# Encoder trunk on eight cores: the first FFN's first three chunks multiplied together, splits moved, stores over two queues

## The chip, the cores and the metric

The kernel runs on the 8 cores of one Trainium2 chip. Every core computes its own 64 of the 512 tokens; nothing is exchanged between cores. The metric is the device time in microseconds of the slowest core. Engines are called as in the profile: PE (TensorE, matmuls), PEld (its weight loads), DVE (VectorE), ACT (ScalarE), POOL (GpSimd), SP (SyncE, which here only issues DMAs; SPq and ACTq are the DMA issues of SP and ACT).

## The reference

```python
def rmsnorm(x, g):
    y = xf * lax.rsqrt(jnp.mean(xf * xf, axis=-1, keepdims=True) + EPS)
    return y * g
def swiglu(h, w_gate, w_up, w_down):
    return (jax.nn.silu(h @ w_gate) * (h @ w_up)) @ w_down
h = x                                   # 512 tokens x 1024
for layer in range(2):                  # even mixer (A and B), then odd mixer C
    h = h + mixer(rmsnorm(h, mixer_norm[layer]))
    h = h + swiglu(rmsnorm(h, ffn_norm[layer]), w_gate[layer], w_up[layer], w_down[layer])
return rmsnorm(h, final_norm)
```

All is float32. D_FF is 2816, that is 22 tiles of 128. In layer 0 a core needs its own tokens and the window around them (184 tokens, W), since the second mixer attends to them; in layer 1 only its own 64.

## The kernel before

Weights stream in chunks of 512 KB (eight tiles of 128 x 128) through places in SBUF. The list SLOTS orders all chunks: the projections and attention of layer 0, then eo (the output projection, 8 chunks), u0 (44 chunks: gate, gate, up, up for each of 11 pairs of hidden tiles), d0 (22), c (24), oo (8), u1 (44), d1 (22). Every engine walks the same list of slots in its own program, in order; what an engine does in slot s for the chunk of an earlier slot is given by a lag. Semaphores join the engines. All order is thus written out: an instruction that waits holds everything behind it on its engine.

In u0 the products keep nearly full precision by splitting both sides into a high part (fp32r) and a low rest. For the weights, ACT writes the high part and DVE the rest (`split`, L868 on ACT and L1141 on DVE). The parts go to a ring of four buffers, chosen by the chunk's number modulo 4: two in w_hi and w_lo, two in wf_hi and wf_lo, so the split of chunk n waits until chunk n - 4 was multiplied. The slot at which a split stands comes from `_split_slot` (L179): chunk 0 to 3 of u0 at three slots ahead of u0's first slot, then two, one and none. For chunk 2 and 3 ACT also waits until both halves of the attention output o are copied (o_act, o_dve), as wf_hi and wf_lo lie where attention's tiles lay.

For the activations, `residual` adds the banks of eo to x on DVE (L1230), ACT writes x times gain as high part (L922) and squares x (L925), DVE writes the low rest (L1243), two 128-row tiles at a time, j = 0 to 3. POOL adds the four squares to one (L1499). `pair_product` (L505) then does one tile of one chunk: the weight's high part by high and low x (368 columns), and its low part by high x (184). `use` (L667) walks the eight tiles k of one chunk into one PSUM bank, i modulo 8 for chunk i of u0. After chunk 1, `residual_norm` (L526) sums the squares over the partitions by ones into bank 7 (L532), two matmuls. ACT takes the square root (L882), DVE inverts it (L1148), and from then on each pair of hidden tiles is worked off: `gate_lows`, `gate`, `gate_silu`, `gate_scaled` for the gate banks, `up_lows`, `up` for the up banks (b = 4 * (q % 2) + 2), `hidden_high` and `hidden_low`. Chunk 7 waits for the root, as it uses bank 7. In between ACT issues DMAs for the bias and mask of layer 1 (L1091, L1092) and for constants and the final gain (L1094, L1096); POOL combines bias and mask (L1556) once they have landed.

SP loads chunk after chunk (L471); a load waits until the place's chunk before it was split or multiplied. At the end ACT scales the left half of the output rows (fin_act, L1130) and DVE the right half (fin_dve, L1479), and SP stores four pieces of 64 KB, first ACT's two, then DVE's (L491).

Of the kernel before, what the change touches and what calls it, by code (L numbers as in the profile page):

```python
# [26 lines left out]
P = 128  # L27
# [82 lines left out]
RING_FIRST = HILO // 2  # L110
WIDE = [c for c in SPLIT if c >= U0]
# [67 lines left out]
def _split_slot(c):  # L179

    if c < U0:
        return max(SLOT_OF[c] - 2, 0)

    before, n = raw_before(c), WIDE_NO[c]
    after = 0 if before is None else SLOT_OF[before] + 2
    after = max(after, SLOT_OF[WIDE[n - RING]] + 2 if n >= RING else AT["u0", 0] - 3 + n)
    return max(after, SLOT_OF[c] - 3)
# [20 lines left out]
def build(nc, xT, gains, consts, tabK, tabA, tabB, tabBq, lnc, cmask, bias, fin_rows, streams, out):  # L208
    ctx = ExitStack()
    with ctx:  # L210
# [88 lines left out]
        w_early = sb("w_early", [P, CHUNKS_IN[EARLY] * 8 * P])  # L299
# [4 lines left out]
        w_ring2 = sb("w_ring2", [P, CHUNKS_IN[RING2] * 8 * P])  # L304

# [105 lines left out]

        def parts(c):

            a, b = split_cols(c)
            if c >= U0:
                n = WIDE_NO[c] % RING
                if n < RING_FIRST:
                    return w_hi[:, n, :], w_lo[:, n, :]
                return wf_hi[:, n - RING_FIRST, :], wf_lo[:, n - RING_FIRST, :]
            n = SPLIT_NO[c] % HILO  # L420
            cols = slice(n % 2 * 4 * P, n % 2 * 4 * P + b - a)
            return w_hi[:, n // 2, cols], w_lo[:, n // 2, cols]
# [24 lines left out]
        def _(sp):  # L447
# [40 lines left out]
            for a, done in ((0, fin_act), (S // 2, fin_dve)):  # L488
                sp.wait_ge(done, 1)
                for hd in range(2):  # L490
                    sp.dma_start(out[:, hd * S + a:hd * S + a + S // 2], rows[hd * NQ:(hd + 1) * NQ, a:a + S // 2]  # L491
                                 ).then_inc(stored, 16)
# [3 lines left out]
        def _(pe):  # L496
# [29 lines left out]
            def residual_norm(name):  # L526
                n = ("f0", "od").index(name)
                pe.wait_ge(acc_done, 3 * n + 3)
                pe.wait_ge(o_act, 8)
                pe.wait_ge(o_dve, 8)  # L530
                for a in range(2):
                    last = mm(ps[:, 7, 0:W], ones, sq_b[:, 0, a * W:(a + 1) * W], start=(a == 0), stop=(a == 1))  # L532
                last.then_inc(ss_done, 1)
# [132 lines left out]

            def use(phase, i):  # L667
# [69 lines left out]
                elif phase == "u0":  # L737
# [3 lines left out]
                    if part == 2 and q >= 2:  # L741
                        pe.wait_ge(up_done, q - 1)
                    if i == 7:
                        pe.wait_ge(root_done, ROOT_AT["f0"])
                    for k in range(KT):
                        if i == 0:
                            pe.wait_ge(xb_low, k + 1)
                        last = pair_product(ps[:, i % 8, :], tile(c, k), xb0[:, k, :, :], k == 0, k == KT - 1)
# [53 lines left out]
            for s in range(NS):  # L802
# [46 lines left out]
                if SLOTS[s] in (("u0", 1), ("c", 1)):  # L849
                    residual_norm({"u0": "f0", "c": "od"}[SLOTS[s][0]])  # L850
# [13 lines left out]
        def _(act):  # L864
# [3 lines left out]
            def split(c):  # L868
# [4 lines left out]
                if c >= U0 and RING_FIRST <= WIDE_NO[c] < RING:  # L873
                    act.wait_ge(o_act, 8)
                    act.wait_ge(o_dve, 8)
# [63 lines left out]
            def up_lows(q):  # L939
                act.wait_ge(chunk_used, after_chunk("u0", 4 * q + 3))  # L940
                act.wait_ge(gate_sum, q + 1)
                b = 4 * (q % 2) + 2
# [64 lines left out]
            for s in range(NS):  # L1007
# [71 lines left out]
                if phase == "u0" and i % 4 == 1:  # L1079
                    if i == 1:  # L1080
                        root(rms_b[:], 7, W, "f0", DM)
# [48 lines left out]
            copy(rows[:, 0:S // 2], rows[:, 0:S // 2], row_scale).then_inc(fin_act, 1)  # L1130

        @block.vector
        def _(dve):
# [126 lines left out]
            def up(q):  # L1260
# [3 lines left out]
                b = 4 * (q % 2) + 2  # L1264
# [217 lines left out]
        def _(pool):  # L1482
# [9 lines left out]
            def residual(name, j):  # L1492

                n = ("f0", "od").index(name)
                pool.wait_ge(sqb_done, 4 * n + j + 1)
                if j:
                    if j > 1:
                        pool.wait_ge(acc_done, 3 * n + j - 1)
# [24 lines left out]
            for s in range(NS):  # L1523
# [24 lines left out]
                for name, j, bank in residual_groups(s):  # L1548
                    if name == "od":
                        own_scaled(j)  # L1550
                    residual(name, j)
# [151 lines left out]
```

## Time and profile before

| | |
|---|---|
| median of 3 runs | 469.31 us (468.04 to 469.98) |
| profiled execution | 469.53 us |
| its span, slowest core (6) | 467.5 us |
| spans of all cores | 463.9 to 467.5 us |
| PE, DVE, ACT, POOL busy | 437.2, 270.6, 227.2, 62.9 us |
| mean granted clock, core 6 | 0.988 of full speed |
| read from HBM | 105.88 MB, 227 GB/s over the span |

A row of a timeline reads: start in us, duration in us, engine, line, operation, output <- input, partitions x elements, number of instructions merged, and in brackets the engine's idle time before it and what ended it. The programs' names stand without their numbers, so xb also covers xb0. A row of a windows table gives for each engine its busy time and in brackets its instructions, then the granted clock of TensorE, the DMA engines' share and their GB/s.

### The profile page before, as it was taken

To read this page: it belongs to the slowest core of one execution; us is meant where nothing else is said; L and a number is where in the kernel's file an instruction comes from. 1 tells how busy PE (TensorE), PEld (TensorE's weight loads), DVE (VectorE), ACT (ScalarE), POOL (GpSimd) and SP (SyncE) were. 2 spreads that over 40 slices of the span, in tenths; PEclk is the share of its full clock that TensorE was granted. 3 is DMA by queue.
4 is the path that set the end of the run, shared out by engine and by line. 5 is a ranking of instruction groups with operands and counts; after the bars stand their busy time and mean duration, and the time that the engine had idled before them with its cause. 6 is when DMAs were issued, how large, how long until landed. Compare 5 with 4: busy or idle time off the path is not lost.

```text
span 467.5 us, 7342 instructions; the slowest of 8 cores (463.9 to 467.5 us)
## 1 busy us (share of the span) xinstructions
PE 437.2 (94%) x2750; PEld 347.7 (74%) x2750; DVE 270.6 (58%) x446; ACT 227.2 (49%) x405; POOL 62.9 (13%) x69
## 2 busy tenths in 40 slices
PE   2899999998989979999999999999899998999994
PEld 1488877775768959989999999999789983333531
DVE  2868456666553186799988885666757643212101
ACT  3734465746363266566667663555565542301201
POOL 1210412342343020320000000001100000000000
PEclk9999999999999988999999999999999999899999
DMA  8994233110163789999997779976499998999991
GB/s 215 318 256 113 68 96 95 46 45 1 45 166 110 234 240 314 317 347 321 328 295 243 212 248 265 354 211 219 157 307 339 336 341 244 320 347 345 317 323 22
DMA packets 33602, 106.61 MB, mean 228 GB/s; under 512 B 3936, under 2 KB 5728, under 8 KB 33568
## 3 DMA queue, kind: packets, MB, share of 16 engines
q1 hardware_dynamic: 32832, 104.85, 71.4%
q10 hardware_dynamic: 736, 1.31, 0.9%
q8 instruction: 22, 0.36, 0.3%
q14 instruction: 12, 0.10, 0.1%
HBM read 105.88 MB, written 0.26 MB: 227 GB/s over the span
## 4 chain that ended last, share of the span: by engine, by line
PE 79%; DVE 6%; ACT 5%; issue 4%; DMA 2%; POOL 1%; SPq 1%; ACTq 1%; DVEq 0%
PE ps L508 22%; PE ps L664 13%; PE ps L509 10%; PE ps L501 4%; PE ps L502 4%; PE ps L503 4%; PE ps L733 3%; DMA x_all<-in_xT 2%; PE ps L570 2%; PE ps L589 2%; PE ps L770 2%; PE ps L562 2%; ACT w_hi L866 1%; DVE w_lo L1139 1%; PE ps L665 1%
## 5 line engine op out<-in xcount | busy, mean ns | idle before, releaser
L508 PE MATMUL ps<-xb,w_hi 128*128 128x368 f32 x240 | 72.4, 370 | 2.8 <-DVE xb L1243 2.8
L508 PE MATMUL ps<-xb,wf_hi 128*128 128x368 f32 x240 | 69.6, 361 | 1.4 <-DVE wf_lo L1139 0.9
L509 PE MATMUL ps<-xb,w_lo 128*128 128x184 f32 x240 | 60.6, 252 | 0.0
L509 PE MATMUL ps<-xb,wf_lo 128*128 128x184 f32 x240 | 59.2, 247 | 0.0
L508 PEld LDWEIGHTS ps<-xb,w_hi 128*128 128x128 f32 x240 | 46.6, 194 | 4.1 <-DVE xb L1243 2.7
L509 PEld LDWEIGHTS ps<-xb,w_lo 128*128 128x128 f32 x240 | 47.4, 197 | 0.0
L508 PEld LDWEIGHTS ps<-xb,wf_hi 128*128 128x128 f32 x240 | 45.1, 188 | 2.1 <-DVE wf_lo L1139 1.4
L509 PEld LDWEIGHTS ps<-xb,wf_lo 128*128 128x128 f32 x240 | 45.9, 191 | 0.0
L1139 DVE TENSOR_TENSOR w_lo<-w_raw,w_hi 128x512 fp32r<-128x512 f32 (+2 forms) x37 | 34.6, 941 | 16.7 <-ACT w_hi L866 16.6
L866 ACT ACTIVATE w_hi<-w_raw 128x512 fp32r<-128x512 f32 (+2 forms) x37 | 27.1, 740 | 10.6 <-PE ps L503 3.5
L501 PE MATMUL ps<-xn_hi,w_hi 128*128 128x512 f32 (+1 forms) x48 | 21.9, 455 | 11.1 <-DVE xn_lo L1338 10.9
L1139 DVE TENSOR_TENSOR wf_lo<-w_early,wf_hi 128x1024 fp32r<-128x1024 f32 x22 | 28.2, 1290 | 4.5 <-ACT wf_hi L866 4.5
L1490 POOL TENSOR_TENSOR p<-p,small 128x512 f32<-128x512 f32 x24 | 25.7, 1080 | 34.2 <-DVE small L1164 34.2
L1139 DVE TENSOR_TENSOR w_lo<-w_early,w_hi 128x1024 fp32r<-128x1024 f32 x21 | 25.6, 1222 | 7.6 <-ACT w_hi L866 7.6
L508 PE MATMUL ps<-h,w_hi 128*128 128x368 f32 x96 | 27.6, 359 | 0.3 <-DVE w_lo L1139 0.3
L866 ACT ACTIVATE wf_hi<-w_early 128x1024 fp32r<-128x1024 f32 x22 | 22.9, 1050 | 2.7 <-PE ps L509 2.4
L509 PE MATMUL ps<-h,w_lo 128*128 128x184 f32 x96 | 23.7, 247 | 0.0
L866 ACT ACTIVATE w_hi<-w_early 128x1024 fp32r<-128x1024 f32 x21 | 22.0, 1051 | 2.7 <-PE ps L509 2.2
L508 PE MATMUL ps<-h,wf_hi 128*128 128x368 f32 x80 | 22.9, 358 | 0.2 <-DVE wf_lo L1139 0.2
L733 PEld LDWEIGHTS ps<-o,w_raw 128*128 128x128 f32 x128 | 20.1, 190 | 3.9 <-issue 3.9
L501 PEld LDWEIGHTS ps<-xn_hi,w_hi 128*128 128x128 f32 (+1 forms) x48 | 8.8, 184 | 18.6 <-issue 12.6
L733 PE MATMUL ps<-o,w_raw 128*128 128x184 f32 x128 | 21.4, 320 | 1.3 <-issue 0.7
(265 smaller groups left out, 991.2 us busy)
## 6 DMA issues: line engine op xcount, KB each, us to landing
w_early<-in_w_u SPq DMA_DIRECT2D x36, 512.0 KB, 13.9
w_early<-in_w_d SPq DMA_DIRECT2D x24, 512.0 KB, 11.7
w_raw<-in_w_u SPq DMA_DIRECT2D x19, 512.0 KB, 9.5
w_early<-in_w_c SPq DMA_DIRECT2D x12, 512.0 KB, 6.5
w_raw<-in_w_d SPq DMA_DIRECT2D x11, 512.0 KB, 7.6
w_late<-in_w_u SPq DMA_DIRECT2D x10, 512.0 KB, 17.7
w_raw<-in_w_B SPq DMA_DIRECT2D x16, 256.0 KB, 3.1
w_raw<-in_w_eo SPq DMA_DIRECT2D x8, 512.0 KB, 5.2
```

Of the source, the lines that this page charges most:

```text
L501: mm(dst, lhs[0], rhs[0], start=first, stop=False, **kw)
L502: mm(dst, lhs[0], rhs[1], start=False, stop=False, **kw)
L503: return mm(dst, lhs[1], rhs[0], start=False, stop=final, **kw)
L508: mm(halves(dst[:, 0:2 * n], n), lhs[0], pair, start=first, stop=False, skip_group_check=True)
L509: return mm(dst[:, 0:n], lhs[1], pair[:, 0, :], start=False, stop=final, skip_group_check=True)
L562: last = mm(dst, qB[:, buf, Q_LO[r]:Q_LO[r] + P], kB[:, buf, :], start=True, stop=True)
L570: last = nc.tensor.transpose(ps[:, PTB + t % 2, k * P:(k + 1) * P], p[:, t % 4, k * P:(k + 1) * P], ident)
L664: mm(ps[0:NQ, bank, 0:n], lhs, w[:, 0:n], start=first, stop=final)
L733: last = mm(ps[:, m // 2, (m % 2) * W:(m % 2 + 1) * W], raw_tile(c, j), o[:, k, :], start=(k == 0 and m % 2 == 0), stop=(k == 7), skip_gro ...
L866: return nc.scalar.activation(out, in_, ACT.Copy, scale=scale)
L1139: return tt(out, full, high.bitcast(F32), sub)
L1490: tt(pu, pu, rden[:, t:t + 1].to_broadcast([P, n]), mul).then_inc(norm_done, 1)
```

## The change

- Chunks 0, 1 and 2 of u0 are multiplied together (`first_chunks`): for each tile k of x, the three chunks' products of this tile, into banks 0, 1 and 6. It waits at its start for the split of chunk 2.
- TensorE sums the squares: after every second tile, two matmuls by ones from that pair's squares into bank 5, eight in all instead of two. POOL's three adds for this norm go.
- Banks: chunks 2 and 3 use banks 6 and 7 (`feed_bank`), the norm bank 5. Chunk 5 instead of 7 waits for the root, and chunk 6 now waits for the first `up`.
- The splits of chunks 0 to 3 stand one slot sooner: four, three, two and one slots ahead of u0's first. That of chunk 3 so comes ahead of the residual instead of behind it.
- wf_hi and wf_lo (with w_ring2, which later takes their place) lie below w_early instead of above it; the splits of chunks 2 and 3 wait for the last use of xq, kA and qA instead of o.
- ACT issues the stores of the half it scaled, behind a wait for its own scaling; SP those of DVE's half.

```diff
+TOGETHER = 3
...
-    after = max(after, SLOT_OF[WIDE[n - RING]] + 2 if n >= RING else AT["u0", 0] - 3 + n)
-    return max(after, SLOT_OF[c] - 3)
+    after = max(after, SLOT_OF[WIDE[n - RING]] + 2 if n >= RING else AT["u0", 0] - 4 + n)
+    return max(after, SLOT_OF[c] - 3) if n >= RING else after
...
+        def feed_bank(i):
+
+            return i + 4 if i in (2, 3) else i % 8
...
-            for a, done in ((0, fin_act), (S // 2, fin_dve)):
-                sp.wait_ge(done, 1)
-                for hd in range(2):
-                    sp.dma_start(out[:, hd * S + a:hd * S + a + S // 2], rows[hd * NQ:(hd + 1) * NQ, a:a + S // 2]
-                                 ).then_inc(stored, 16)
+            sp.wait_ge(fin_dve, 1)
+            for hd in range(2):
+                sp.dma_start(out[:, hd * S + S // 2:(hd + 1) * S], rows[hd * NQ:(hd + 1) * NQ, S // 2:S]).then_inc(stored, 16)
...
+            def first_chunks(c):
+
+                pe.wait_ge(w_lo_ready, SPLIT_NO[c + TOGETHER - 1] + 1)
+                for k in range(KT):
+                    pe.wait_ge(xb_low, k + 1)
+                    for n in range(TOGETHER):
+                        last = pair_product(ps[:, feed_bank(n), :], tile(c + n, k), xb0[:, k, :, :], k == 0, k == KT - 1)
+                        if k == KT - 1:
+                            last.then_inc(chunk_used, 1)
+                    if k % 2 == 1:
+                        pe.wait_ge(sqb_done, k // 2 + 1)
+                        for a in range(2):
+                            last = mm(ps[:, 5, 0:W], ones, sq_b[:, k // 2, a * W:(a + 1) * W], start=(k == 1 and a == 0),
+                                      stop=(k == KT - 1 and a == 1))
+                last.then_inc(ss_done, 1)
...
-                    if part == 2 and q >= 2:
-                        pe.wait_ge(up_done, q - 1)
-                    if i == 7:
+                    if part == 2 and q:
+                        pe.wait_ge(up_done, max(q - 1, 1))
+                    if i == 5:
                         pe.wait_ge(root_done, ROOT_AT["f0"])
+                    if i == 0:
+                        first_chunks(c)
+                    if i < TOGETHER:
+                        return
...
-                    act.wait_ge(o_act, 8)
-                    act.wait_ge(o_dve, 8)
+                    act.wait_ge(chunk_used, after_chunk("B", 15))
+                    act.wait_ge(score_done, 3 * RANK["A", 3] + 3)
...
-                b = 4 * (q % 2) + 2
+                b = feed_bank(4 * q + 2)
...
-                        root(rms_b[:], 7, W, "f0", DM)
+                        root(rms_b[:], 5, W, "f0", DM)
...
             copy(rows[:, 0:S // 2], rows[:, 0:S // 2], row_scale).then_inc(fin_act, 1)
+            act.wait_ge(fin_act, 1)
+            for hd in range(2):
+                act.dma_start(out[:, hd * S:hd * S + S // 2], rows[hd * NQ:(hd + 1) * NQ, 0:S // 2]).then_inc(stored, 16)
...
                 for name, j, bank in residual_groups(s):
                     if name == "od":
                         own_scaled(j)
-                    residual(name, j)
+                        residual(name, j)
```

## Rows read from the trace of the kernel before

**Rows 1.** Core table: span of a core and its mean granted clock.

```profile
core 6: 467.5 us, clock 0.988
```

**Rows 2.** Timeline of PE, core 6, at the seam from eo to u0.

```profile
170.45 0.41 PE L508 MATMUL ps<-xb,w_hi 128*128 128x368 f32 x1 [1.20 <-DVE xb L1243]
...
180.17 0.81 PE L532 MATMUL ps<-sq_b,cst 128*128 128x184 f32 x4
180.69 0.46 PE L508 MATMUL ps<-xb,wf_hi 128*128 128x368 f32 x1
...
189.75 0.36 PE L508 MATMUL ps<-xb,wf_hi 128*128 128x368 f32 x1
```

**Rows 3.** Windows of 1 us: core 6 at the seam, core 7 at 394.

```profile
172.00:173.00 1.00, 0.30 (x2) 0.08 (x1) 1.00 (x3) 1.00 (x5) 0.86 (x2) 0.93 0.86 225
173.00:174.00 1.00, 0.83 (x2) 0.50 (x2) 1.00 (x1) 1.00 (x4) 0.90 (x1) 0.50 1.02 328
...
179.00:180.00 1.00, 1.00 (x7) 1.00 (x6) 0.03 (x1) 0.07 (x1) 0.00 (x0) 0.66 1.01 344
...
394.00:395.00 1.00, 0.52 (x4) 0.42 (x4) 0.41 (x2) 0.23 (x1) 0.00 (x0) 1.00 1.00 299
395.00:396.00 1.00, 0.15 (x4) 0.07 (x3) 0.97 (x3) 0.00 (x0) 0.00 (x0) 1.00 1.06 234
```

**Rows 4.** Timeline of POOL, core 6, at the seam.

```profile
171.82 3.19 POOL L1499 TENSOR_TENSOR sq_b<-sq_b 128x368 f32<-128x368 f32 x3 [17.24 <-ACT sq_b L925]
```

**Rows 5.** Timeline of DVE, core 6, same stretch.

```profile
168.83 0.99 DVE L1230 TENSOR_TENSOR x_res<-ps,x_res 128x368 f32<-128x368 f32 x2
...
172.10 3.44 DVE L1243 SCALAR_TENSOR_TENSOR xb<-x_res,gain,xb 128x184 fp32r<-128x184 f32 x4
...
187.34 0.53 DVE L1265 TENSOR_TENSOR hid<-ps,by_low 128x368 f32<-128x368 f32 x1
...
200.25 2.00 DVE L1139 TENSOR_TENSOR wf_lo<-w_early,wf_hi 128x1024 fp32r<-128x1024 f32 x1
```

**Rows 6.** Timeline of ACT, core 6, same stretch.

```profile
166.49 1.06 ACT L866 ACTIVATE wf_hi<-w_raw 128x1024 fp32r<-128x1024 f32 x1 [0.21 <-DVE o L1353]
...
176.72 1.06 ACT L866 ACTIVATE w_hi<-w_raw 128x1024 fp32r<-128x1024 f32 x1 [1.94 <-PE ps L509]
177.79 1.28 ACT L882 ACT_TABLE_LOAD   x1
181.02 0.41 ACT L882 ACTIVATE rms_b<-ps,gain 128x184 f32<-128x184 f32 x1 [1.95 <-PE ps L532]
...
182.78 1.28 ACT L937 ACT_TABLE_LOAD   x1
...
184.07 0.51 ACT L937 ACTIVATE gated<-gated 128x368 f32<-128x368 f32 x1
...
188.86 2.04 ACTq L1096 DMA_DIRECT2D o<-in_fin_rows  x2
191.00 1.06 ACT L866 ACTIVATE w_hi<-w_top 128x1024 fp32r<-128x1024 f32 x1 [2.00 <-issue]
```

**Rows 7.** What PE waited for, core 6, 176 to 210: total us, times, longest.

```profile
PE ps L508 <- DVE wf_lo L1139: 0.9, 2, 0.7
```

**Rows 8.** SP's issue of u0's chunk 3; DMA issues of eo, page part 6.

```profile
158.68 0.33 SPq L471 DMA_DIRECT2D w_raw<-in_w_u  x1
...
w_raw<-in_w_eo SPq DMA_DIRECT2D x8, 512.0 KB, 5.2
```

**Rows 9.** The last 5 us, core 6: ACT's scaling, stores, line L491.

```profile
462.69 0.51 ACT L866 ACTIVATE rows<-rows,small 128x256 f32<-128x256 f32 x1 [0.23 <-DVE small L1148]
463.23 2.45 SPq L491 DMA_DIRECT2D out_y<-rows  x4
...
L491 SPq DMA_DIRECT2D out_y<-rows x4: 532/595/597, 463.2 to 465.1; - x4
...
DMA to landing us min/median/max: 2.0/2.0/2.1
```

More of the change, by code:

```diff
@@ L298, in build @@
         xo = o[:].rearrange("p k w -> p (k w)")[:, S:2 * S].rearrange("p (k n) -> p k n", n=NQ)
-        w_early = sb("w_early", [P, CHUNKS_IN[EARLY] * 8 * P])
         second_ring = ExitStack()
@@ L304, in build @@
         w_ring2 = sb("w_ring2", [P, CHUNKS_IN[RING2] * 8 * P])
+        w_early = sb("w_early", [P, CHUNKS_IN[EARLY] * 8 * P])
         ffn0 = ExitStack()
@@ L524, in first_norm, with residual_norm @@
                 mm(ps[:, 3, :], ones, sq[:, 0, :], start=True, stop=True).then_inc(ss_done, 1)
-            def residual_norm(name):
-                n = ("f0", "od").index(name)
-                pe.wait_ge(acc_done, 3 * n + 3)
+            def residual_norm():
+                pe.wait_ge(acc_done, 3)
                 pe.wait_ge(o_act, 8)
@@ L740, in use @@
                         pe.wait_ge(gate_sum, q - 1)
-                    if part == 2 and q >= 2:
-                        pe.wait_ge(up_done, q - 1)
-                    if i == 7:
+                    if part == 2 and q:
+                        pe.wait_ge(up_done, max(q - 1, 1))
+                    if i == 5:
                         pe.wait_ge(root_done, ROOT_AT["f0"])
+                    if i == 0:
+                        first_chunks(c)
+                    if i < TOGETHER:
+                        return
                     for k in range(KT):
-                        if i == 0:
-                            pe.wait_ge(xb_low, k + 1)
-                        last = pair_product(ps[:, i % 8, :], tile(c, k), xb0[:, k, :, :], k == 0, k == KT - 1)
+                        last = pair_product(ps[:, feed_bank(i), :], tile(c, k), xb0[:, k, :, :], k == 0, k == KT - 1)
                 elif phase == "d0":
@@ L848, in _ @@
                     first_norm()
-                if SLOTS[s] in (("u0", 1), ("c", 1)):
-                    residual_norm({"u0": "f0", "c": "od"}[SLOTS[s][0]])
+                if SLOTS[s] == ("c", 1):
+                    residual_norm()
                 if SLOTS[s] == ("u1", 3):
@@ L1263, in up @@
                     dve.wait_ge(h_done, q)
-                b = 4 * (q % 2) + 2
+                b = feed_bank(4 * q + 2)
                 tt(hid[:], ps[:, b:b + 2, 0:W], by_low[:], add).then_inc(up_done, 1)
@@ L1492, in residual @@
             def residual(name, j):
-                n = ("f0", "od").index(name)
-                pool.wait_ge(sqb_done, 4 * n + j + 1)
+                pool.wait_ge(sqb_done, 4 + j + 1)
                 if j:
                     if j > 1:
-                        pool.wait_ge(acc_done, 3 * n + j - 1)
+                        pool.wait_ge(acc_done, j - 1)
                     tt(sq_b[:, 0, :], sq_b[:, 0, :], sq_b[:, j, :], add).then_inc(acc_done, 1)
```

## The prediction

> **What bounds the kernel now.** I read five views, in this order. The *core table* has core 6 last, at 467.5 us [rows 1]; the page and all rows but one view are of this core. The change touches two places, so I went to the chain of waits and the timelines at these two: the seam between the first output projection (eo) and the first FFN's gate and up products (u0), at 165 to 205 us, and the last 5 us. Behind the seam TensorE is busy without a gap until the next seam, so a microsecond won before 205 us should reach the end; in the second FFN the transfers run at full share, but they start when the TensorE frees their places, so they move with it.
>
> At the seam the reader should see three things. First, *TensorE*: its first product starts at 170.45 after 1.20 us of idle time, the sum of squares for the norm at 180.17, chunk 2 at 180.69 and chunk 6 at 189.75 [rows 2]. Four chunks thus take 9.06 us, 2.265 each, and one of their eight pair products 0.283 us. Chunks 0 and 1 took 9.7 us between them, partly waiting for the low halves of x, partly at a granted clock of 0.50, the lower level of 1.2 GHz, that TensorE fell to at 172.9, after a second of its waits in a row; it lasts 6.7 us [rows 3]. Second, *VectorE*: the last four low halves take 3.44 us, 0.86 each [rows 5], while GpSimd adds squares from 171.82 on [rows 4]. Third, *ScalarE*, from the square root on: root, a gate copy, a split, a table load, SiLU at 184.07, two DMA issues, splits, and, behind two more issues of 2.04 us, the split of chunk 8 at 191.00 [rows 6]. VectorE works off what this leaves and ends the split of chunk 11 at 202.25 [rows 5]. TensorE *waits* for splits twice there, 0.9 us [rows 7]. So on core 6 the time at which chunk 11 starts is set by the root at 181.02 and the chain behind it, not by TensorE, which had been early. This decides the forecast.
>
> **The change, part by part.**
>
> *Two splits move ahead of the residual.* Split 2 now ends ScalarE's wait for VectorE's copy of o; in its place split 3 runs there. VectorE's first residual add at 168.83 stood right behind split 2, whose ScalarE half began at 166.49 with 0.21 us of waiting for that copy [rows 5, 6]. Split 3 drops this wait, so the add and the first product come 0.2 us sooner: 170.25. What is queued behind a late chunk 3 is now the whole residual; its load was issued at 158.68 and loads of this size landed in 5.2 us [rows 8], 163.9, while it is wanted at 166.3 (166.49 less the 0.21). Cost nothing, with 2.4 us in hand.
>
> *GpSimd's three adds go, TensorE sums instead.* With GpSimd off, I take VectorE's last four lows at the pace of the first ones, but price it at nothing: three chunks a tile make TensorE ask for low half 7 only after 21 products and three sums.
>
> *Tile by tile.* 24 products by 0.283 are 6.8 us. One sum took from 180.17 to 180.69, 0.52 us [rows 2]; four make 2.1. The three that are new cost 1.56 us of TensorE, maybe 0.1 us more each for the switch back. 170.25 + 8.9 = 179.15 at full clock. Before, chunk 2 ended at 182.95, so TensorE is 3.8 us ahead. Most of this comes from filling its waits and from not falling to the low clock.
>
> *Root.* Split 4 stands ahead of the root on ScalarE and reuses chunk 0's parts. Chunk 0 now ends late: after 21 products and three sums its last begins, 170.25 + 5.94 + 1.56 = 177.75, and ends by 178.2. Split 4 then takes from 176.72 to 177.79, 1.07 us, and the table load 1.28 [rows 6]: 178.25 + 1.07 + 1.28 = 180.6. The sums (179.15 and 0.3 to arrive) are no longer waited for. Root 181.02 to 180.6: **0.4 us** gained of the 3.8. Bounds: 0.1 (each switch 0.1 us, no head start) and 0.6. For the new limit the load's price matters: in the trace SiLU follows its load of 182.78 at 184.07, so a load costs 1.28 [rows 6]. The Trainium skill (ScalarE: Activation LUTs, What ACT_TABLE_LOAD costs) adds a drain of about 1.38 us to every switch; by it the root would stand at 182.0. The trace shows no such drain, and the sum goes by the row.
>
> *The new bank wait.* The up products of chunks 2 and 3 lie in banks 6 and 7, so chunk 6 waits until VectorE has read them. TensorE would be there at 179.15 + 3 x 2.265 = 185.95. The read is at 187.34 [rows 5] and takes 0.53; 0.4 sooner it ends at 187.5. TensorE stands for 1.5 us; nobody but chunk 6 is queued behind. This gives back part of the 3.8, and the splits of chunks 8 to 11 take the rest: chunk 11 starts when its split ends, 202.25 - 0.4. The price of bank wait on top of that is nothing. For it to cost, VectorE would have to be 4 us late. On cores whose TensorE never waited for splits the gain may be larger, but they end earlier anyway.
>
> *The output.* Four stores were issued by one queue from 463.23 on, 2.45 us for all, the last at 465.1, and landed 2.0 us behind their issue [rows 9]. Now SP issues two, no later than at 463.23, and ScalarE two from the end of its own half, 462.69 + 0.51 = 463.2. The last issue starts one slot, 0.63 us, after the first, at 463.86, instead of three: **1.25 us** sooner. Nothing is queued behind ScalarE's two. The nearest rows for an issue on ScalarE's queue are 2.04 us for two, beside full transfers [rows 6]: by them 0.85 us would be left. With the transfers at rest I take 1.2; bounds 0 and 1.3. The Trainium skill (DMA: Bandwidth & Descriptors, Rules for kernel authors) says that spreading DMAs over queues brings no bandwidth since they share engines, and saves only issue time; issue time is what the rows show here, so it would change the sum by little.
>
> *The ring's second half elsewhere* only drops waits; its new place is written from 163 us on, when its old users are long done. Priced at nothing.
>
> Sum: 0.4 + 1.2 = 1.6 us. The profiled execution took 469.53 for a span of 467.5; it becomes 467.9. That run stands 0.22 over the median of those shown, 469.31. **Forecast 467.7 us**, -0.34%. Its own range is 466.2 to 469.2: the two bounds (0.1 to 1.9 us) and about 0.4 us each way for which core is last and whether it meets a low clock in the second FFN, as core 6 did.
>
> **Rivals.**
>
> *TensorE, not the chain, sets 202 us.* For: on core 7 no split was waited for at all, and an engine's lead of 3.8 us is real. Against: 0.9 us of waiting already on core 6 [rows 7]. It would give 3.8 + 1.2 = 5.0 us: 464.3. Chance 0.14, mostly since the DMA issues in ScalarE's chain vary from core to core and could be shorter.
>
> *The clock stays low at the seam.* The idle 1.2 us ahead of the first product remains, and the bank wait adds 1.5. If the fall comes at 172.9 for 6.7 us as now [rows 3], each product takes 0.52 us instead of 0.283: 6.7 x (1 - 0.283/0.52) = 3.05 us lost before chunk 0 is done. The root comes at 183.65, 2.6 us later than before, the sum is +1.4, **470.7, slower than before**. It decides from 3.5 us at low clock on (3.5 x 0.456 = 1.6). Against it: core 7 stood idle for 1.33 of 2 us at 394 to 396 and kept its clock [rows 3], and behind 170.25 there is no wait left. Chance 0.08.
>
> *The output doesn't gain*, as one store waits for another in the engines: -0.4, 468.9. Chance 0.06.
>
> *A table load drains*, 1.38 us more on the root: +1.0 - 1.2, 469.1. Chance 0.03; the skill's section above is its only source.
>
> *The moved splits don't do what they should*: chunk 3 is late and holds the residual. Each us late is a us on the root; 2 us past the spare time give +0.4, 469.7. Chance 0.03.
>
> **How the numbers follow.** The main case has 0.66. The range must leave out at most 2 in 10; it reaches from 464.8, which cuts off half of the first rival, to 470.4, which cuts off the worse half of the second: **464.8 to 470.4**. A difference of 0.5% (2.35 us) is about what a measurement of this kernel tells from no change. Faster by more is below 466.96: the first rival's 0.14 and a quarter of the main case, 0.16: 0.30. Slower by more is above 471.66: the tail of the low clock and of the late chunk, 0.06. Within: 0.64.
>
> **What would show it.** In the changed profile: no row of three GpSimd adds at 172; first product at 170.2 to 170.3; granted clock 1.00 from 170 to 190; the first three chunks done near 179.2; the square root at 180.6 right behind its table load, with no wait for TensorE; chunk 6 after a wait of some 1.5 us for VectorE's up sum; chunk 11 at 201.9; TensorE's waits between 176 and 210 grown from 0.9 to 3.5 us or more; two store issues on SP and two on ScalarE, and 3.1 us instead of 4.3 from the last scaling to the span's end. I am wrong if the root is well ahead of 180.6, if the waits don't grow, or if the granted clock falls.

## The result, and the profile after

| | before | after |
|---|---|---|
| median of 8 runs each, side by side | 468.93 us | 466.15 us (465.58 to 467.12) |
| ratio, with its 95% interval | | 0.9944 [0.993, 0.9957], 2.6 us sooner |
| profiled execution, its slowest core | 469.53 us, 467.5 us | 465.96 us, 464.0 us |

In some executions of every kernel the cores of one die, or of both, run at a lower mean clock and take longer; all ratios here, and the medians from here on, are of executions without this (468.72 us for the kernel before, as one of its eight is such).

The forecast was 467.7 us and a range of 464.8 to 470.4. The time lies inside, 1.55 us under the forecast. Some 0.6 of this is the kernel before itself, which took 468.72 here and 469.31 in the runs from which the forecast started; the rest is the change, 2.6 us where I had 1.6. The likeliest case was to end at 466.2, but by its own terms (469.31 less 1.9 and 0.4) it ends at 467.0, so the result lies 0.8 us outside it, and in the range only by the width that the first rival gave. It is faster by a little over the 0.5%, the case that I gave 0.30.

The core table of the kernel after (span, mean granted clock), to be read beside [rows 1]:

```profile
core 0: 461.9 us, clock 0.997
core 1: 464.0 us, clock 0.999
...
core 6: 462.3 us, clock 1.000
```

The slowest core is now core 1, and it is last only because it comes to the seam late: its last eo chunk starts at 168.31, that of core 6 before at 166.52 (first lines of the two fences below). Absolute times of the two pages can't be compared. From here on a **seam time** is the time since the start of a core's own last eo chunk, read from the timeline of each core.

From the timeline of PE of the kernel before, core 6:

```profile
166.52 2.73 PE L733 MATMUL ps<-o,w_raw 128*128 128x184 f32 x16 [0.61 <-DVE o L1353]
...
199.15 0.44 PE L508 MATMUL ps<-xb,wf_hi 128*128 128x368 f32 x1 [0.27 <-DVE wf_lo L1139]
...
202.30 0.43 PE L508 MATMUL ps<-xb,wf_hi 128*128 128x368 f32 x1 [0.67 <-DVE wf_lo L1139]
```

Timeline of PE after, core 1 (the rows of before are [rows 2]):

```profile
168.31 2.73 PE L751 MATMUL ps<-o,w_raw 128*128 128x184 f32 x16 [0.61 <-DVE o L1376]
171.91 0.41 PE L511 MATMUL ps<-xb,w_hi 128*128 128x368 f32 x1 [0.88 <-DVE xb L1266]
...
173.64 0.81 PE L681 MATMUL ps<-sq_b,cst 128*128 128x184 f32 x4
174.16 0.46 PE L511 MATMUL ps<-xb,w_hi 128*128 128x368 f32 x1
...
180.55 0.81 PE L681 MATMUL ps<-sq_b,cst 128*128 128x184 f32 x4
...
186.72 0.44 PE L511 MATMUL ps<-xb,w_hi 128*128 128x368 f32 x1 [0.89 <-DVE w_lo L1162]
...
189.42 0.41 PE L511 MATMUL ps<-xb,wf_hi 128*128 128x368 f32 x1 [0.22 <-DVE hid L1288]
```

The idle time ahead of the first product fell from 1.20 to 0.88 us, so the first product stands at seam time 3.60 instead of 3.93. No idle time follows until chunk 5. Chunk 3 starts at 12.76; before, chunk 2 started at 14.17 and chunk 3 at 16.51 (core 6). TensorE is 3.75 us ahead, as forecast. The windows of 1 us, to be read beside [rows 3], show why:

```profile
172.00:173.00 1.00, 1.00 (x8) 1.00 (x8) 1.00 (x4) 1.00 (x4) 0.00 (x0) 1.00 0.00 0
173.00:174.00 1.00, 1.00 (x9) 1.00 (x9) 1.00 (x4) 1.00 (x4) 0.00 (x0) 1.00 0.58 70
179.00:180.00 1.00, 1.00 (x10) 1.00 (x8) 0.00 (x0) 0.00 (x0) 0.00 (x0) 1.00 0.93 352
```

TensorE is busy all through at a granted clock of 1.00, and so on all eight cores; before, all eight had fallen to the low level at the seam.

The timeline of ACT after, core 1 (of before, [rows 6]):

```profile
180.25 1.06 ACT L886 ACTIVATE w_hi<-w_raw 128x1024 fp32r<-128x1024 f32 x1 [4.93 <-PE ps L512]
181.33 1.28 ACT L902 ACT_TABLE_LOAD   x1
182.62 0.42 ACT L902 ACTIVATE rms_b<-ps,gain 128x184 f32<-128x184 f32 x1
...
190.26 1.22 ACTq L1116 DMA_DIRECT2D o<-in_fin_rows  x2
191.59 1.07 ACT L886 ACTIVATE w_hi<-w_top 128x1024 fp32r<-128x1024 f32 x1 [1.19 <-issue]
```

The root is where the forecast had put it in order: behind split 4 and the table load, with no wait for the sums. Its seam time is 14.31 on every core. Before it was 14.50 on core 6 and 14.07 to 15.28 over the cores. The two issues behind which split 8 stands took 1.22 us here and 1.18 to 1.44 on all cores; before, 2.04 on core 6, and 1.35 to 2.52 over the cores.

Now the stretch that surprised. The timeline of all engines of the kernel before, core 6 (its rows of DVE and POOL, beside the last of [rows 5]):

```profile
195.19 5.98 POOL L1556 TENSOR_TENSOR bt<-cm,bt 128x368 f32<-128x368 f32 x4 [20.18 <-DMA cm<-in_cmask]
...
195.85 1.33 DVE L1258 TENSOR_TENSOR gated<-gated,rms_b 128x368 f32<-128x368 f32 x1
197.10 1.99 DVE L1139 TENSOR_TENSOR wf_lo<-w_early,wf_hi 128x1024 fp32r<-128x1024 f32 x1
199.02 0.53 DVE L1265 TENSOR_TENSOR hid<-ps,by_low 128x368 f32<-128x368 f32 x1
```

and of the kernel after, core 1:

```profile
196.44 0.53 DVE L1281 TENSOR_TENSOR gated<-gated,rms_b 128x368 f32<-128x368 f32 x1
196.90 1.22 DVE L1162 TENSOR_TENSOR wf_lo<-w_early,wf_hi 128x1024 fp32r<-128x1024 f32 x1
197.11 6.92 POOL L1578 TENSOR_TENSOR bt<-cm,bt 128x368 f32<-128x368 f32 x4 [40.74 <-DMA cm<-in_cmask]
...
199.27 2.00 DVE L1162 TENSOR_TENSOR wf_lo<-w_early,wf_hi 128x1024 fp32r<-128x1024 f32 x1
```

POOL's four adds of bias and mask start at the same seam time, 28.7 before and 28.8 after. VectorE's operations that read two SBUF tensors are slower beside them: a split takes 2.00 us instead of 1.22, a `gated` 1.33 instead of 0.53. Before, core 6 met them with a `gated`, split 10 and split 11; after, split 10 comes through ahead of them at 1.22, and split 11 is the first to be hit. It ends at seam time 33.0 (33.2 on core 6) instead of 35.73, 2.5 us sooner, where I had allowed for 0.4. Seven of the eight cores are like this; on core 3 split 10 too takes 2.01 us, and split 11 ends at 33.9.

TensorE's waits between 176 and 210, core 1 (before: [rows 7]):

```profile
PE ps L511 <- DVE w_lo L1162: 0.9, 1, 0.9
PE ps L511 <- DVE hid L1288: 0.2, 1, 0.2
```

The first is chunk 5 waiting for its split, which I had not foreseen; the second is the new bank wait, 0.2 us and not 1.5, since the first wait had already taken most of it. Chunk 6 itself starts at seam time 21.1, near the 187.5 - 166.52 = 21.0 of the forecast.

The end, core 1 (before: [rows 9]):

```profile
460.26 0.51 ACT L886 ACTIVATE rows<-rows,small 128x256 f32<-128x256 f32 x1 [0.23 <-DVE small L1171]
460.64 1.15 SPq L495 DMA_DIRECT2D out_y<-rows  x2
460.80 1.17 ACTq L1153 DMA_DIRECT2D out_y<-rows  x2
```

From the end of the last scaling, 460.77, to the span's end, 464.0, it is 3.2 us; before, 463.20 to 467.5, 4.3. So the stores give 1.1 us. The rest is the seam: chunk 16 of u0 starts at seam time 44.6 to 45.3 instead of 45.25 to 47.45 (mean 44.8 instead of 46.5), 1.7 us on the mean, 2.2 on the latest core. A mean of this kind moves by itself while the clock falls at the seam: e1_stores_only, an experiment below whose seam is that of the kernel before, has 47.05.

### The profile page after: what moved, and what is told of

Same layout as the page of the kernel before. It is cut to its first block, busy times and chain, and to the rows that moved or that the text cites. A ratio compares the mean times of both kernels' runs of the same rounds, so it can differ in the third digit from the quotient of the medians.

```text
span 464.0 us, 7361 instructions; the slowest of 8 cores (461.4 to 464.0 us)
## 1 busy us (share of the span) xinstructions
PE 436.4 (94%) x2762; PEld 348.7 (75%) x2762; DVE 267.5 (58%) x446; ACT 227.6 (49%) x405; POOL 61.5 (13%) x66
## 3 DMA queue, kind: packets, MB, share of 16 engines
q10 hardware_dynamic: 896, 1.44, 1.1%
## 4 chain that ended last, share of the span: by engine, by line
PE 83%; ACT 5%; DVE 4%; issue 3%; DMA 2%; POOL 1%; SPq 0%; ACTq 0%; DVEq 0%
PE ps L511 24%; PE ps L666 13%; PE ps L512 10%; PE ps L504 5%; PE ps L505 4%; PE ps L506 4%; PE ps L751 4%; PE ps L572 2%; PE ps L591 2%; DMA x_all<-in_xT 2%; PE ps L790 2%; PE ps L564 2%; ACT w_hi L886 1%; ACT sw L886 1%; PE ps L667 1%
## 5 line engine op out<-in xcount | busy, mean ns | idle before, releaser
L511 PE MATMUL ps<-xb,w_hi 128*128 128x368 f32 x240 | 70.6, 362 | 1.9 <-DVE w_lo L1162 0.9
L512 PE MATMUL ps<-xb,w_lo 128*128 128x184 f32 x240 | 59.5, 248 | 0.0
L511 PEld LDWEIGHTS ps<-xb,w_hi 128*128 128x128 f32 x240 | 45.2, 188 | 2.9 <-DVE w_lo L1162 1.7
L511 PEld LDWEIGHTS ps<-xb,wf_hi 128*128 128x128 f32 x240 | 45.1, 188 | 1.4 <-DVE xb L1266 0.7
L512 PEld LDWEIGHTS ps<-xb,w_lo 128*128 128x128 f32 x240 | 45.9, 191 | 0.0
## 6 DMA issues: line engine op xcount, KB each, us to landing
w_early<-in_w_u SPq DMA_DIRECT2D x36, 512.0 KB, 14.6
```

The lines of the kernel that those rows point to most:

```text
L511: mm(halves(dst[:, 0:2 * n], n), lhs[0], pair, start=first, stop=False, skip_group_check=True)
L512: return mm(dst[:, 0:n], lhs[1], pair[:, 0, :], start=False, stop=final, skip_group_check=True)
```

## The experiments

All stand beside runs of the kernel before on the same chip. This table collects what I read from each core's timeline: the seam times of the root and of the start of chunk 16 (the range over the cores), and from the start of the last eo chunk to the span's end. For the four kernels from e5_bias_late to e8_table_first there are no ratios, so what they do to the time of the slowest core stays open, and is read from the traces instead; the last column holds for them the cores alone whose mean clock was 0.989 or more (four each, none in e6).

| kernel | root | chunk 16 | rest |
|---|---|---|---|
| before | 14.07-15.28 | 45.25-47.45 | 297.4-301.0 |
| after | 14.31 | 44.6-45.3 | 295.7-296.4 |
| e2_seam_only | 14.31 | 44.6-45.5 | 296.7-297.7 |
| e4_kept_busy | 13.07 | 44.2-44.5 | 296.4-296.7 |
| e5_bias_late | 13.99-15.46 | 45.1-46.6 | 297.6-298.8 |
| e6_gain_late | 14.05-15.39 | 45.2-46.5 | - |
| e7_after_late | 14.31 | 43.6-43.9 | 294.7-294.9 |
| e8_table_first | 13.09 | 44.0-45.5 | 295.0-296.6 |
| e10_pool_sums | 12.44 | 42.8-44.3 | 294.0-295.3 |
| e11_late_table_banks | 13.09 | 42.5-42.7 | 293.6-294.2 |
| e12_all_pool_sums | 11.22 | 40.8-41.2 | 291.8-292.4 |
| e13_busy_stores_late | 12.75 | 43.9 | 295.0 |

**The parts of the change, one by one**

e1_stores_only is the kernel before with the change's stores alone:

```diff
-            for a, done in ((0, fin_act), (S // 2, fin_dve)):
-                sp.wait_ge(done, 1)
...
+            sp.wait_ge(fin_dve, 1)
...
+            act.wait_ge(fin_act, 1)
+            for hd in range(2):
+                act.dma_start(out[:, hd * S:hd * S + S // 2], rows[hd * NQ:(hd + 1) * NQ, 0:S // 2]).then_inc(stored, 16)
...
```

> The kernel before with the stores alone changed: ScalarE issues the two stores of its half, SP the other two; nothing at the seam. My theory (issue time is what the stores cost): 1.1 us faster than before, with 3.2 us instead of 4.3 from the end of the last scaling to the end of the span, and TensorE's rows at the seam unchanged. The rival (stores wait for each other in the engines): no change.

Measured: ratio 0.9981 [0.9969, 0.9994], 0.9 us. The end of core 6:

```profile
461.87 0.51 ACT L864 ACTIVATE rows<-rows,small 128x256 f32<-128x256 f32 x1 [0.23 <-DVE small L1149]
...
462.25 1.17 SPq L490 DMA_DIRECT2D out_y<-rows  x2
462.40 1.30 ACTq L1131 DMA_DIRECT2D out_y<-rows  x2
```

From 462.38 to the end of this core's span at 465.6 it is 3.2 us, as in the kernel after. The step on the output holds.

e2_seam_only is the change without its stores:

```diff
-            act.wait_ge(fin_act, 1)
-            for hd in range(2):
-                act.dma_start(out[:, hd * S:hd * S + S // 2], rows[hd * NQ:(hd + 1) * NQ, 0:S // 2]).then_inc(stored, 16)
...
+            for a, done in ((0, fin_act), (S // 2, fin_dve)):
...
```

> The changed kernel with the four stores put back on SP. If the parts add up: 1.5 us faster than before (2.6 measured for the whole less 1.1), and 4.3 us from the last scaling to the end. By my prediction's step for the seam it should be only 0.4 us faster; the two traces already speak against that.

Measured: 0.997 [0.9952, 0.9988], 1.4 us (0.6 to 2.3), and the seam of the kernel after (table). The forecast had 0.4 for this part. With the 0.9 of e1 it makes up the change's 2.6 within the intervals: the two parts add up.

e3_splits_only is the kernel before with the two earlier splits and the ring's new place:

```diff
-    after = max(after, SLOT_OF[WIDE[n - RING]] + 2 if n >= RING else AT["u0", 0] - 3 + n)
+    after = max(after, SLOT_OF[WIDE[n - RING]] + 2 if n >= RING else AT["u0", 0] - 4 + n)
...
-                    act.wait_ge(o_act, 8)
-                    act.wait_ge(o_dve, 8)
+                    act.wait_ge(chunk_used, after_chunk("B", 15))
...
```

> The kernel before with only the first four splits one slot sooner and the second half of the ring in its new place; chunks 0 to 2 one after the other, GpSimd sums. Theory (the splits move only the residual's start, 0.3 us): 0 to 0.3 us faster than before, first product 3.6 instead of 3.93 us behind the start of the last eo chunk, the root where it was or later by the phase of the clock. Rival (the gain comes from the split of chunk 3 being out of the way behind the residual): 1 us or more faster.

Measured: 0.9991 [0.9969, 1.0013], no difference clear of noise. The first product came to 3.60, so the 0.33 us belong to these splits, but the low clock remained on all cores and the root spread from 13.6 to 15.2. Its mean is 14.4, before 14.6: what is left of the head start is smaller than this spread.

**What the low clock was worth**

e4_kept_busy leaves the old order and puts nine needless pair products, into a bank that is overwritten later, where TensorE waited for the low halves in chunk 0:

```diff
+                            for _ in range((0, 0, 1, 0, 2, 2, 2, 2)[k]):
+                                pair_product(ps[:, 6, :], tile(c, 0), xb0[:, 0, :, :], True, True)
                             pe.wait_ge(xb_low, k + 1)
```

> The kernel before with nine extra pair products into an unused bank in the waits of chunk 0 (one ahead of its tile 2, two ahead of each of tiles 4 to 7), so that TensorE is not idle there; they change no result. Theory A (the low clock at the seam is what the change takes away): granted clock 1.00 at the seam on all cores, root 1.5 us or more sooner than before, 1 to 2 us faster. Theory B (the order of chunks and splits brings it, the clock does not matter since the chain behind the root sets the time): clock 1.00, root sooner, but less than 0.5 us faster.

Measured: 0.9947 [0.9927, 0.9967], 466.55 us, 2.5 us (1.5 to 3.4), with no part of the change in it. A window of 1 us on core 1, and from its timeline the sum and the root:

```profile
173.00:174.00 1.00, 0.81 (x7) 0.58 (x5) 1.00 (x3) 1.00 (x4) 0.86 (x2) 1.00 0.96 262
```

```profile
179.66 0.81 PE L532 MATMUL ps<-sq_b,cst 128*128 128x184 f32 x4
...
180.51 0.41 ACT L884 ACTIVATE rms_b<-ps,gain 128x184 f32<-128x184 f32 x1 [0.47 <-PE ps L532]
```

At the same work on the other engines, POOL's adds included, the clock stays at 1.00 on all cores, the root comes at 13.07 on all of them, and TensorE's waits hold none for a split. So the fall of the clock, with what it set off behind the root, had cost about as much as the whole change brings. By the medians it is also more than the seam part of the change, though the two intervals overlap; the change's own root is 1.24 us behind this one.

**Why the chain behind the root was shorter**

Two candidates: the long issues on ScalarE's queue, and the adds on GpSimd. e5_bias_late keeps the kernel before and moves the adds away, behind the chunks at which they are called:

```diff
                 if phase == "u0" and i in (22, 26, 30, 34):
+                    pool.wait_ge(chunk_used, after_chunk("u0", i))
```

> The kernel before; GpSimd's four adds on the bias table wait for chunks 22, 26, 30 and 34 of u0 and so leave 195 to 201 us, where they run beside VectorE's splits of chunks 10 and 11. Theory (that overlap is what made those splits late on the cores that end last): no wait for splits left between 176 and 210 us on any core, chunk 16 of u0 at most 46.5 us behind the last eo chunk's start instead of 47.5, 0.7 to 1.5 us faster. Rival (the chain behind the root is late anyway): 0 to 0.3 us.

e6_gain_late moves the issues of constants and final gain from slot 4 of u0 to slot 30:

```diff
-                if past(s) == ("u0", 4):
+                if past(s) == ("u0", 30):
```

> The kernel before; ScalarE's three DMA issues ahead of the split of chunk 8 (constants and final gain, 1.7 to 2.9 us on its queue) come 26 slots later. Theory (the length of these issues on ScalarE decides which core is late): split 8 some 2 us sooner on every core, no waits for splits 10 and 11, 0.7 to 1.5 us faster. Rival (GpSimd's overlap alone is the cause): splits of chunks 10 and 11 still take 2.0 us, 0 to 0.3 us faster.

Measured: in neither does TensorE wait for a split of chunks 8 to 11 on any core. With e5, on core 4 (timelines of ACT and DVE):

```profile
190.15 1.21 ACTq L1096 DMA_DIRECT2D o<-in_fin_rows  x2
...
196.76 1.22 DVE L1139 TENSOR_TENSOR wf_lo<-w_early,wf_hi 128x1024 fp32r<-128x1024 f32 x1
...
198.93 1.22 DVE L1139 TENSOR_TENSOR wf_lo<-w_early,wf_hi 128x1024 fp32r<-128x1024 f32 x1
```

both splits take 1.22 us, and on core 0, with issues of 1.8 us, split 11 still ends at 33.9. With e6, on core 4:

```profile
189.64 1.04 ACT L866 ACTIVATE w_hi<-w_top 128x1024 fp32r<-128x1024 f32 x1
...
196.84 6.26 POOL L1556 TENSOR_TENSOR bt<-cm,bt 128x368 f32<-128x368 f32 x4 [21.63 <-DMA cm<-in_cmask]
...
197.09 2.01 DVE L1139 TENSOR_TENSOR wf_lo<-w_early,wf_hi 128x1024 fp32r<-128x1024 f32 x1
```

the split beside the adds takes 2.01 us as before, but begins early enough: split 11 ends at 31.9 to 33.3 over the cores. The stall of the kernel before thus needed both, and long issues at that: in the kernel before TensorE waits for both splits on cores 0, 4 and 6 alone, where the issues take 2.02 to 2.52 us, and not where they take 1.35 to 1.95. Either removal ends it. TensorE then runs from chunk 3 to chunk 16 without a wait, 29.1 us on every core of e5, so chunk 16 hangs on TensorE's own start alone. What is left of the spread there, 1.5 us, is the clock's. Whether the slowest core ends 0.7 to 1.5 us sooner, as I expected of each, is not shown.

e7_after_late puts both edits into the kernel after.

> The changed kernel with both of these taken out of the way (bias adds wait for chunks 22 to 34, the constants' and gain's DMAs 26 slots later). If the chain behind the root holds the changed kernel down to chunk 13, as its waits on all cores say, TensorE's waits for splits 8 to 13 go: 1 to 1.5 us faster than the changed kernel, 0.990 to 0.992 of the kernel before. If not, no change from 0.994.

Measured: only the waits of chunks 5 and 6 remain, chunk 16 starts at 43.6 to 43.9, and the four cores that can be compared end some 1.1 us sooner, from the last eo chunk's start, than those of the kernel after. So the change, too, still ran into this chain: in the kernel after, chunk 11 starts right at the end of its split, at 33.0 to 34.0.

**What stood between the last product and the root**

e8_table_first takes the root's table load off the path: a needless square root behind the last square loads the table while ScalarE waits for TensorE.

```diff
+                if past(s) == ("eo", 7):
+                    nc.scalar.activation(row_scale, gain[:, EPS_COL:EPS_COL + 1], ACT.Sqrt)
```

> The changed kernel with a square root of one column put ahead of the split of chunk 4 on ScalarE, so that the function's table is loaded while ScalarE is idle. Theory (split 4 and the table load behind chunk 0's last product set the root in the changed kernel): root 13.1 instead of 14.3 us behind the start of the last eo chunk, limited by the sums; the 0.9 us wait for split 5 and the later ones get shorter by up to 1.2 us: 0.991 to 0.993 of the kernel before. Rival (the root is not what the chain hangs on): root sooner, time unchanged at 0.994.

Measured: on core 2

```profile
174.28 1.28 ACT L1058 ACT_TABLE_LOAD   x1
...
179.21 1.06 ACT L886 ACTIVATE w_hi<-w_raw 128x1024 fp32r<-128x1024 f32 x1 [3.42 <-PE ps L512]
180.36 0.42 ACT L902 ACTIVATE rms_b<-ps,gain 128x184 f32<-128x184 f32 x1
```

the root comes at 13.09 on all cores, 1.22 sooner, and chunk 5 0.6 sooner. It can't come earlier than this here, as split 4 ends and the sums are done just ahead of it. But the splits of 10 and 11 keep nearly their old place, as the adds of GpSimd, whose mask is issued behind the root, begin sooner too (seam time 27.7 to 28.9, after 28.6 to 29.6). TensorE's waits on core 3 show it:

```profile
PE ps L511 <- DVE wf_lo L1164: 1.4, 2, 0.7
PE ps L511 <- DVE hid L1290: 0.3, 1, 0.3
...
```

Chunk 16 there is at 45.5, 0.2 later than on the same core of the kernel after, and its rest of 296.6 no better than the 296.4 of the kernel after's worst core; the comparable cores without this wait (2, 4 and 5) end 0.3 to 0.8 sooner than their like. Most of a gain at the root is again given back by the chain.

e10_pool_sums is the kernel after with the squares summed by GpSimd again, and one sum on TensorE behind the three chunks instead of four in between:

```diff
-                    if k % 2 == 1:
-                        pe.wait_ge(sqb_done, k // 2 + 1)
...
+                pe.wait_ge(acc_done, 3)
+                for a in range(2):
+                    last = mm(ps[:, 5, 0:W], ones, sq_b[:, 0, a * W:(a + 1) * W], start=(a == 0), stop=(a == 1))
...
```

> The changed kernel, but GpSimd adds the four squares again and TensorE sums once behind the three chunks instead of four times between them. Theory (TensorE's three extra sums delay chunk 0's last product, and it alone sets split 4 and the root): root 1.5 us sooner, 12.8 instead of 14.3 us behind the last eo chunk's start, chunk 3 at 11.2 instead of 12.8, and 0.5 to 1 us faster than the changed kernel (0.992 to 0.993 of the kernel before), if VectorE's low halves, slower again beside GpSimd, are still ahead of TensorE. Rival (the low halves slowed to 0.86 us hold TensorE, and a wait at the seam brings the low clock back): root at 14.3 or later, at or behind the changed kernel.

Measured: 0.9895 [0.9877, 0.9914], 464.43 us, against 0.9944 for the change. On core 0:

```profile
172.05 3.23 POOL L1520 TENSOR_TENSOR sq_b<-sq_b 128x368 f32<-128x368 f32 x3 [16.92 <-ACT sq_b L943]
...
177.44 0.81 PE L680 MATMUL ps<-sq_b,cst 128*128 128x184 f32 x4
...
179.51 0.41 ACT L900 ACTIVATE rms_b<-ps,gain 128x184 f32<-128x184 f32 x1
```

GpSimd is long done when TensorE gets there, the clock stays at 1.00, and chunk 3 starts at 10.89 instead of 12.76, the root at 12.44 instead of 14.31. Three sums cost 1.87 us: 0.52 each, and 0.1 more for the product behind each (0.46 us for its first matmul instead of 0.36). The part of the change that gives the sums to TensorE is a loss of some 2 us: 2.3 by the two ratios, though taken on two chips, and 2.1 between e11 and e12 below on one chip.

**Put together**

e11_late_table_banks has the edits of e7 and e8, and banks chosen so that chunk 6 needs not wait; the sums stay on TensorE:

```diff
-            return i + 4 if i in (2, 3) else i % 8
+            return (i + 4) % 8 if i % 4 >= 2 else i % 8
...
-                    if part == 2 and q:
-                        pe.wait_ge(up_done, max(q - 1, 1))
+                    if part == 2 and q >= 2:
+                        pe.wait_ge(up_done, q - 1)
...
```

> The changed kernel with the bias adds and the gain's DMAs late, the table loaded ahead of split 4, and the up banks swapped for all pairs, so that chunk 6 waits for no bank. If the three waits are separate: only the wait for split 5 is left, 0.5 us, chunk 6 no later than its split at 20.0, chunk 16 of u0 some 42.6 us behind the last eo chunk's start (43.7 with the late issues alone, 44.8 in the changed kernel), 0.989 to 0.991 of the kernel before. If chunk 6 is held by its split rather than by the bank, it starts at 20.1 and no sooner.

Measured: 0.9885 [0.9866, 0.9904], 463.7 us. One wait of 0.3 us for a split is left, and all cores lie within 0.2 us at chunk 16.

e12_all_pool_sums adds the edit of e10.

> The same with GpSimd's adds and one sum by TensorE. Root 11.6 to 12 us behind the last eo chunk's start, chunk 3 at 11.2; chunks 5 and 6 then wait for their splits, which hang on the root. 0.5 to 1.2 us faster than the version without: 0.987 to 0.989. If it is not faster than that, the splits behind the root, not TensorE's own work, set the time.

Measured: **0.984 [0.9822, 0.9858], 461.7 us, 7.5 us under the kernel before** and the best of all. ACT on core 7:

```profile
175.47 1.28 ACT L1056 ACT_TABLE_LOAD   x1
...
178.51 1.06 ACT L884 ACTIVATE w_hi<-w_raw 128x1024 fp32r<-128x1024 f32 x1 [1.54 <-PE ps L512]
179.66 0.42 ACT L900 ACTIVATE rms_b<-ps,gain 128x184 f32<-128x184 f32 x1
```

The root is at 11.22, 1.87 ahead of e11's as between e10 and the kernel after, and now chunk 16 (40.9 on the mean, 42.6 in e11) moves by 1.7 of it. Once the chain is clear of the issues and the adds, nearly all of what is won at the root arrives.

e13_busy_stores_late asks how much the tile by tile order is needed: the old order kept busy as in e4, with the early splits, the stores and the late issues and adds.

> The kernel before in its old order (chunks 0, 1, 2 one after the other, GpSimd's sum), kept busy in the waits of chunk 0, with the early splits, the stores over two queues and the late issues. If the order tile by tile were what the change lives on, this stays behind the changed kernel; by the theory that the clock is what it won, it is at 0.992 to 0.994 of the kernel before, level with or ahead of the changed kernel, with chunk 16 at 43.9 on all cores.

Measured: 0.9906 [0.9889, 0.9923], 464.71 us. The old order, so mended, is at least level with the change as it was made: its interval ends at 0.9923, where the change's begins at 0.993, though they ran on two chips. Against e12 it lacks 3.0 us, and 3.0 at chunk 16. Both have GpSimd's sums; e12 also has the tile by tile order, the earlier table load and other banks, so this is the price of the order, the load and the banks together: what the order is worth of it was not isolated. With the sums on TensorE it is worth next to nothing: e7, which differs from e13 in the order, the sums and the banks, takes 294.7 to 294.9 us from the last eo chunk's start to the end, e13 295.0.

All four kernels of this last batch came out faster than I had expected: 0.9895 for 0.992 to 0.993 (e10), 0.9885 for 0.989 to 0.991 (e11), 0.984 for 0.987 to 0.989 (e12) and 0.9906 for 0.992 to 0.994 (e13). They are best compared with one another.

## Why the prediction was right, and where it was wrong

**The output: right.** 1.2 us forecast, 1.1 in the spans, 0.9 by e1. The nearest row, issues of 2.04 us on ScalarE's queue, did not apply: two issues took 1.17. That this is because the transfers are at rest, as I had argued, is not shown: in the kernel after two issues took 1.22 us at 190 us as well, where the DMA engines' share is 0.98 to 1.05.

**First product, clock, TensorE's lead: right.** First product 0.33 sooner (0.2 forecast). Granted clock 1.00, and the rival in which it stays low fell. TensorE's lead over core 6 of before was 3.75 us (3.8 forecast). Moved splits and the late chunk 3 cost nothing.

**Root: right in mechanism, short in size on core 6.** It stands behind split 4 and the table load without waiting for the sums. On core 6 the gain was 0.19 us, inside my bounds of 0.1 to 0.6: the 0.1 for each switch back to the products, which I had kept for the lower bound, is real (0.3 for the three ahead of split 4). The root follows its load at once, 181.33 + 1.28 = 182.61 and 182.62 in the row. The Trainium skill (ScalarE: Activation LUTs, What ACT_TABLE_LOAD costs) adds a drain of about 1.38 us to a switch; the trace disagrees: from the end of split 4, 181.31, to the root it is 1.31 us, load included, and moving the load away in e8 gained 1.22.

**The failed step: "chunk 11 starts when its split ends, 202.25 - 0.4".** The first half held; chunk 11 still starts as its split ends. The second half, that the chain behind the root moves rigidly with it, did not: relative to the last eo chunk, split 11 came 2.5 us sooner on core 6. Of this 0.2 is the root, 0.6 the shorter issues, and 0.8 each a `gated` and split 10, which get past ahead of GpSimd's adds. I had taken the chain's length, 21.2 us from root to split 11 on core 6, as fixed; after it is 18.9. It held two variable terms that stood in my rows: issues of 2.04 us that could be shorter (1.44 on core 6 after), and splits of 2.00 us beside GpSimd's adds, which begin when the mask has landed, some 11 us behind its issue, and not when VectorE gets there. Each operation that gets past ahead of them saves its own 0.8 us on top of the lead that let it past. e5 and e6 show that either cause alone ends the stall. Why the issues were shorter after the change is not shown. They went with the clock: with the issues in their old place they took at most 1.65 us in the five kernels whose clock stays at 1.00 (after, e2, e4, e8, e10), and on some cores 2.06 to 2.52 in each of the four whose clock falls (before, e1, e3, e5). I had named the issues in a rival ("could be shorter") at 0.14 and given them no share in the main case.

**The term that was mis-sized: the seam, 0.4 us forecast, 1.4 by e2, and 1.7 by the mean of the cores.** A second reason is that I read one core. The low clock began and ended at other times on other cores (6.8 us of it on seven cores, 3.4 on core 7), which spread the roots over 1.2 us and made the slowest core of each run a bad draw. Full clock gives every core the same 14.31; e4 prices full clock at 2.5 us in the old order. I took core 6 for the typical last core and let 0.4 us stand for "which core is last".

**The waits.** I forecast 3.5 us or more between 176 and 210 from a 1.5 us bank wait and the unmoved chain. The view shows 1.1: a wait for split 5 of 0.9 that I had missed (split 5 stands behind the root on ScalarE, and behind VectorE's reciprocal), and 0.2 for the bank. The view leaves short waits out: from chunk 4 to chunk 16 core 1 needed 29.4 us, and core 7 of before, which waits for nothing, 26.9, so TensorE lost 2.5 us there. From chunk 3 to chunk 16 it needed 32.1 us on core 6, before 30.6, so of its lead of 3.75 us 1.5 was given back, not 3.4.

**The rivals.** That TensorE sets the time was half right: the change came between the chain moving by 0.4 and by TensorE's 3.8. That the output doesn't gain, that the clock stays low, that the table load drains and that the splits come late are all refuted by rows of the kernel after. The low clock at 398 to 401 us that core 6 alone had before did not occur after. The prediction took it as chance; one profile each can't settle it.

## What to carry to other kernels

Don't extend one core's chain rigidly: list which of its terms are tied to the point that moves and which are not (a DMA issue whose length differs from core to core, another engine's work released by a landing), and read them on all cores. Keep TensorE busy over a seam, with real work or even with needless products, before rearranging anything: here that alone was worth as much as the change. Leave a reduction on an idle engine rather than put it between TensorE's products, and keep DMA issues out of the stretch in which the issuing engine sets the pace.

## What the runs showed of the hardware

- The two issues of the final gain from ScalarE took 1.35 to 2.52 us in u0's first slots, differing from core to core of one execution, and 1.15 to 1.49 us in slot 30 of the same phase (e6, e7, e11 to e13); two stores at the end 1.15 to 1.30. The transfers' load does not decide it: the DMA engines' share was 0.99 beside the 2.04 us of before (core 6, 189 to 191), and 0.98 to 1.05 beside the 1.22 of after (core 1, 190 to 192).
- VectorE beside GpSimd's adds: a split of 1.22 us takes 2.00, while `hid` out of PSUM stays at 0.53, in the midst of them (199.02 above). The Trainium skill (SBUF — State Buffer, SBUF: two separate sides) says that VectorE's operations with two SBUF inputs and GpSimd's share ports and that the loser blocks for the whole instruction. The trace agrees, on which operations are hit and on the blocking. In e5 on core 4 the add ends at 231.12, 0.84 us after the split that was running when it began (230.28), and the `gated` begun meanwhile ends at 231.52, 0.40 us after the add. They take turns, and what an operation loses here is what the other still had to run. The timeline of all engines there:

```profile
229.06 1.22 DVE L1139 TENSOR_TENSOR w_lo<-w_top,w_hi 128x1024 fp32r<-128x1024 f32 x1
...
229.35 1.77 POOL L1557 TENSOR_TENSOR bt<-cm,bt 128x368 f32<-128x368 f32 x1 [52.83 <-PE ps L509]
...
230.20 1.32 DVE L1258 TENSOR_TENSOR gated<-gated,rms_b 128x368 f32<-128x368 f32 x1
```

- Idle time alone did not tell whether the clock falls: at the seam all eight cores fell to the lower level of 1.2 GHz (0.50) after their waits, while at 394 us a core idle for 1.33 of 2 us kept 2.4 GHz [rows 3]. With nine needless products in the seam's waits none fell.
